# Contiguous first loads, quarters of the key and value chunk between them, no warm-up matmuls, and an earlier place for the row sums

### Which function is being tuned?

```python
h = _rmsnorm(x, norm1_w[layer])
proj = h @ w_in[layer]
qa, ka, va, qb, fb, ib, gb = jnp.split(proj, SPLIT_POINTS, axis=-1)
ya = _swa_sink_attention(qa, ka, va, q_norm_w[layer], k_norm_w[layer], attn_sinks[layer])
yb = _hgrn2(qb, fb, ib, gb, lower_bounds[layer], hgrn_gnorm_w[layer])
x = x + (jnp.concatenate([ya, yb], axis=-1) @ w_out[layer]).astype(x.dtype)
h = _rmsnorm(x, norm2_w[layer])
gate, up = jnp.split(h @ w_gate_up[layer], 2, axis=-1)
x = x + ((jax.nn.silu(gate) * up) @ w_down[layer]).astype(x.dtype)
```

### What does the change do?

The four first chunks and the first x block are laid out in memory part by part, so that each part is one contiguous piece; the key and value chunk is read in quarters, one behind each of the last four parts of F; only the first norm's weights are read first of the constants, the others behind the x block; the seven warm-up matmuls are dropped; and `ss` of the next block stands directly behind `fev` instead of behind I.

```diff
-WARM_UP = 7
+KV_QUARTERS = 4
+WARM_UP = 0
...
         else:
             add(*[("fev", r, p) for p in pairs])
+        if not last:
+            add(("ss", r + 1))
         add(*own.get((r, 1), []))
...
-        if not last:
-            add(("ss", r + 1))
         add(*own.get((r, 3), []))
...
-            sp.dma_start(w_raw[SLOT[name]][:, PART[k]], dram["w"][CHUNKS.index(name), :, PART[k]]).then_inc(first_w_loaded[name][k], 16)
-
-        sp.dma_start(consts[:], dram["consts"]).then_inc(consts_in, 16)
+            sp.dma_start(w_raw[SLOT[name]][:, PART[k]], dram["w_first"][FIRST.index(name), k]).then_inc(first_w_loaded[name][k], 16)
+
+        def load_kv_quarter(q):
+            cols = slice(W_EL // KV_QUARTERS * q, W_EL // KV_QUARTERS * (q + 1))
+            sp.dma_start(w_raw[SLOT["KV"]][:, cols], dram["kv_first"][q]).then_inc(w_loaded[SLOT["KV"]], 16)
+
+        sp.dma_start(consts[:, 0:KT], dram["consts"][:, 0:KT]).then_inc(n1w_in, 16)
...
-                        sp.dma_start(x_raw[s][:, k0:k1, :], dram["xT"][r, :, k0:k1, :]).then_inc(first_x_loaded[part], 16)
+                        sp.dma_start(x_raw[s][:, k0:k1, :], dram["x_first"][k0:k1].rearrange("k p t -> p k t")).then_inc(first_x_loaded[part], 16)
                         for k in range(k0, k1):
                             load_part(FIRST[k // KH], k % KH)
+                            if k >= KH:
+                                load_kv_quarter(k - KH)
+                    sp.dma_start(consts[:, KT:], dram["consts"][:, KT:]).then_inc(consts_in, 16)
```

More of the change, by code:

```diff
@@ L76 @@
 N_SLOTS = 10
-CONST_WIDTH = {"ident": P, "n1w": KT, "gnw": 1, "qk_weight_T": 2, "qk_weight": 2 * ROPE, "sink": N_KV * 4, "lb": 2 * HG,
+CONST_WIDTH = {"n1w": KT, "ident": P, "gnw": 1, "qk_weight_T": 2, "qk_weight": 2 * ROPE, "sink": N_KV * 4, "lb": 2 * HG,
                "rope": (TT + 1) * 2 * ROPE, "penalty": CHUNK}
@@ L476, in build_in @@
     gu_bank = [st_bank] + [misc[(MISC_AT[("h2", 0, 1), ""] + i) % N_MISC] for i in range(N_MISC)]
-    consts_in, causal_in = sem("consts_in"), sem("causal_in")
+    n1w_in, consts_in, causal_in = sem("n1w_in"), sem("consts_in"), sem("causal_in")
     w_loaded = [sem(f"w_loaded{s}") for s in range(N_SLOTS)]
@@ L572, in _ @@
             if kind == "load":
-                load(step[1])
+                if step[1] != "KV":
+                    load(step[1])
             elif kind == "xload":
@@ L589, in _ @@
                         sp.wait_ge(pj_full, proj_done("G", 0))
-                    sp.dma_start(x_raw[s][:], dram["xT"][r]).then_inc(x_loaded[s], 16)
+                    sp.dma_start(x_raw[s][:], dram["xT"][r - 1]).then_inc(x_loaded[s], 16)
             elif kind == "xmload":
@@ L661, in _ @@
         use_table(EXP_TABLE)
-        act.wait_ge(consts_in, 16)
+        act.wait_ge(n1w_in, 16)
         for step in PLAN:
@@ L667, in _ @@
                 s = SLOT[name]
-                act.wait_ge(w_loaded[s], 16 * loads_of_slot(name))
+                act.wait_ge(w_loaded[s], 16 * (KV_QUARTERS if name == "KV" else loads_of_slot(name)))
                 act.activation(w_hi[s][:], w_raw[s][:], ACT.Copy).then_inc(w_hi_ready, 1)
@@ L694, in _ @@
                 r = step[1]
+                if r == 0:
+                    act.wait_ge(consts_in, 16)
                 ps = wait_misc(act, step)
@@ L1173, in in_chunks @@
             return tile[:].rearrange("p h (c s) -> p (h c) s", s=CHUNK)
-        dve.wait_ge(consts_in, 16)
+        dve.wait_ge(n1w_in, 16)
         dve.wait_ge(pool_set, 1)
@@ L1200, in _ @@
                 r = step[1]
+                if r == 0:
+                    dve.wait_ge(consts_in, 16)
                 dve.wait_ge(squared, len(FIRST_X) + r)
@@ L1517, in laid_out @@
         "w": np.stack([chunk(name) for name in CHUNKS]),
+        "kv_first": chunk("KV").reshape(P, KV_QUARTERS, -1).transpose(1, 0, 2),
+        "w_first": np.stack([chunk(name).reshape(P, KH, -1).transpose(1, 0, 2) for name in FIRST]),
         "causal": causal[:, None, :].astype(np.uint32),
@@ L1536, in laid_out @@
         each.append({
-            "xT": np.stack([turned[core - r] if r <= core else empty for r in range(ROUNDS)]),
+            "x_first": turned[core].transpose(1, 0, 2),
+            "xT": np.stack([turned[core - r] if r <= core else empty for r in range(1, ROUNDS)]),
             "x_own": blocks[core].reshape(TT, P, D).transpose(1, 0, 2),
```

### Where does the old version spend its time?

How to read it: one execution, slowest core, us unless ns; L and a number is a source line. 1 busy time by engine, 2 the same in 40 slices (tenths; PEclk the granted TensorE clock), 3 DMA queues, 4 the chain that set the end, 5 groups by cost and what they waited for, 6 DMA issues and landing times.

```text
span 510.7 us, 7593 instructions; the slowest of 8 cores (506.2 to 510.7 us)
## 1 busy us (share of the span) xinstructions
PE 489.6 (96%) x3018; PEld 433.5 (85%) x3018; DVE 316.5 (62%) x478; ACT 271.4 (53%) x447; POOL 21.1 (4%) x34
## 2 busy tenths in 40 slices
PE   3898999998999999989999999999999999999997
PEld 1887899998898999879899888988888888888885
DVE  1586743589668286964856637668774665556613
ACT  2458553557755274666667753665655354535511
POOL 2200000000000003100000010000000000000000
PEclk9999999999999999999999999999999999999999
DMA  6994425020200202010003584653366436644002
GB/s 95 237 336 176 165 97 209 27 82 1 82 2 1 83 2 82 2 64 19 1 2 114 210 294 166 227 185 120 128 249 235 159 119 228 247 164 163 4 1 82
DMA packets 11554, 62.07 MB, mean 122 GB/s; under 512 B 1280, under 2 KB 1792, under 8 KB 4864
## 3 DMA queue, kind: packets, MB, share of 16 engines
q1 hardware_dynamic: 11520, 61.59, 35.4%
HBM read 60.54 MB, written 1.05 MB: 121 GB/s over the span
## 4 chain that ended last, share of the span: by engine, by line
PE 53%; issue 35%; ACT 3%; DMA 2%; POOLq 2%; DVEq 2%; SPq 1%; DVE 1%; POOL 0%; ACTq 0%
PE misc L947 12%; PE pj L878 8%; PE pj L879 8%; PE pj L880 8%; PE misc L948 6%; PE st_bank L947 4%; DMA x_raw<-xT 2%; PE st_bank L948 2%; POOLq L618 2%; SPq L567 1%; DVEq L1227 1%; DVEq L1252 1%; PE st_bank L992 1%; PE misc L1131 1%; PE misc L982 1%
## 5 line engine op out<-in xcount | busy, mean ns | idle before, releaser
L1183 DVE TENSOR_TENSOR w_lo<-w_raw,w_hi 128x2048 fp32r<-128x2048 f32 x44 | 99.6, 2289 | 44.7 <-ACT w_hi L669 44.7
L878 PE MATMUL pj<-x_hi,w_hi 128*128 128x256 f32 x320 | 93.6, 292 | 8.3 <-DVE w_lo L1197 8.2
L947 PE MATMUL misc<-h_lo_hi,w_hi 128*128 128x512 f32 (+1 forms) x272 | 95.3, 395 | 0.0
L879 PE MATMUL pj<-x_lo,w_hi 128*128 128x256 f32 x320 | 91.5, 286 | 0.0
L880 PE MATMUL pj<-x_hi,w_lo 128*128 128x256 f32 x320 | 91.4, 286 | 0.0
L669 ACT ACTIVATE w_hi<-w_raw 128x2048 fp32r<-128x2048 f32 x44 | 82.5, 1904 | 9.2 <-DMA w_raw<-w 9.0
L948 PE MATMUL misc<-h_lo_hi,w_lo 128*128 128x256 f32 (+1 forms) x272 | 75.4, 277 | 0.0
L878 PEld LDWEIGHTS pj<-x_hi,w_hi 128*128 128x128 f32 x320 | 62.3, 195 | 11.2 <-DVE w_lo L1197 10.1
L878 PE MATMUL pj<-w_hi,x_hi 128*128 128x512 f32 (+1 forms) x168 | 64.2, 382 | 1.4 <-DVE f_o L1226 1.4
L880 PE MATMUL pj<-w_hi,x_lo 128*128 128x512 f32 (+1 forms) x168 | 63.0, 375 | 0.0
L879 PE MATMUL pj<-w_lo,x_hi 128*128 128x512 f32 (+1 forms) x168 | 62.9, 374 | 0.0
(11 more groups left out here) (197 smaller groups left out, 736.4 us busy)
## 6 DMA issues: line engine op xcount, KB each, us to landing
w_raw<-w SPq DMA_DIRECT2D x44, 1024.0 KB, 6.8
x_raw<-xT SPq DMA_DIRECT2D x7, 1024.0 KB, 4.8
w_raw<-w SPq DMA_DIRECT2D x16, 256.0 KB, 9.8
x_mid<-x_own SPq DMA_DIRECT2D x1, 1024.0 KB, 5.9
y<-x_mid SPq DMA_DIRECT2D x4, 256.0 KB, 2.2
x_raw<-xT SPq DMA_DIRECT2D x3, 256.0 KB, 10.2
n2w<-n2w SPq DMA_DIRECT2D x1, 512.0 KB, 6.8
x_raw<-xT SPq DMA_DIRECT2D x2, 128.0 KB, 7.6
```

The lines of the kernel that those rows point to most:

```text
L878: pe.matmul(to, still[0], moving[0], start=start, stop=False, skip_group_check=True)
L879: pe.matmul(to, still[0], moving[1], start=False, stop=False, skip_group_check=True)
L947: pe.matmul(halves[:, :, rows], still_hi, h2_both[:, :, k, rows], start=start, stop=False, skip_group_check=True)
L1183: dve.tensor_tensor(w_lo[s][:], w_raw[s][:], w_hi[s][:].bitcast(F32), ALU.subtract).then_inc(w_ready, 1)
```

### How fast was the old version?

| | before |
|---|---|
| time, median of 3 runs | 512.7 us (512.41 to 513.13) |
| time of the profiled execution | 512.84 us |
| its span, slowest core | 510.7 us |
| TensorE matmul busy | 489.6 us (96%) |
| TensorE weight load busy | 433.5 us (85%) |
| VectorE busy | 316.5 us (62%) |
| ScalarE busy | 271.4 us (53%) |
| GpSimd busy | 21.1 us (4%) |
| granted TensorE clock, 8 cores | 0.989 to 1.0 |

### What was predicted before the run?

The prediction took the loads to bound the stretch before 43 us, with TensorE hardly waiting behind it. Its terms, -2 -2 -1.2 +1.5, made about -4 us: 508.5 us, range 503.5 to 513.5.

### Faster or slower?

The edit cost 7.2% of the run time.

| | before | after |
|---|---|---|
| time, median of 6 runs each | 512.91 us | 549.75 us |
| ratio, 95% interval | | 1.072 (1.0689 to 1.075) |
| time of the profiled execution | 512.84 us | 549.53 us |
| its span, slowest core | 510.7 us | 547.4 us |
| its spans over the cores | 506.2 to 510.7 us | 533.6 to 547.4 us |

The change made the kernel 7.2% slower. On cores that kept their clock between the rounds (0.965 or more on average) the spans are 530.1 to 537.9 us over the six executions, some 25 us above those before. In some executions of every kernel here a pair of cores runs for a while at a granted clock of 0.81, and the comparisons leave those executions out where others exist; all six of the changed kernel have such a pair, so its time contains it.

A forecast was written before the change was run, and what follows sets the result against it.

The forecast's parts named there:

- its terms for the start: Before 43 us: -2 for later constants, -2 for contiguous parts, -1.2 for F's earlier evacuation, +1.5 for quarters; about -4 us.
- TensorE should just not wait: Behind F in the rounds: the next block's sums need 11.7 us, F about 11.9 us, so TensorE has no wait.
- The three passes behind the load: Squares, split and reduction of the next block, each at most about one 2.29 us pass of 128 x 2048.
- only idle time as something to win or lose: TensorE is busy for 96% of the span, so only its 21.1 us of idle time can be won.
- The opposite case: VectorE lags, TensorE waits about 1 us in each of six rounds, quarters eat the early gain: near 515 us; slower 0.17.
- Contiguous parts: Loads at the start: contiguous pieces raise the early DMA rate somewhat, for another 1 to 3 us of gain.
- The late constants: Before the first product: moving most constants (173.5 KB) behind x saves about 2 us at 80 GB/s.
- The quarters: Three key and value quarters (0.75 MB) precede F's last part, 2.3 us at 333 GB/s, partly waited for: +1.5 us.
- their early arrival: Earlier key and value weights let VectorE evacuate F sooner, taking most of the projection's 1.41 us wait: -1.2 us.
- The part of F that waited 0.75 us: At the start, F's third last part was said to cost 0.75 us of TensorE idle time.
- the warm-up is worth little: At the start: dropping it costs little, as the first product already runs slowly with it, 0.58 against 0.39 us.
- The row sums' new place moves no work: In the rounds: placing the next block's sums behind F's evacuation was said to move no work; no gain was set.

### Why was the prediction wrong?

The prediction was 508.5 us, a gain of 4 us; the kernel took 549.75 us, a loss of 36.8 us. The main cause is the new place of the row sums: TensorE stands still behind F in each of six rounds until VectorE has reduced the squares of the next block. With that one move undone the kernel took 508.5 us, and with that move alone in the old kernel 552.1 us. That the prediction's 508.5 us is also the time with the sums put back is chance, as its terms for the start were off in both directions.

- **The step that failed: "TensorE should just not wait" for the sums.** It set 11.7 us of load, squares, split and reduction against 11.9 us of F. F (12.1 us in the first round) and the load (4.9 us, issued as F begins) came as priced, but the chain took 15.7 us instead of 11.7. The three passes behind the load were put at 6.9 us, each at the 2.29 us of another pass of 128 x 2048, and took 9.2 us: the reduction alone takes 3.58 us (3.83 us in the kernel before), and squares and split together 5.7 us. And nothing was set for ScalarE's queue: the squares stand behind a copy of a small product that TensorE computes between the two halves of F, and begin 1.6 us after the load has landed, up to 6.4 us after it in later rounds. The waits that came of it were 2.1 to 4.2 us, 20.85 us in sum on a core whose clock kept up between them. With the reduction put ahead of the split on VectorE they fell to 4.82 us and the kernel took 509.6 us, with the sums at their new place. That the queue delays the squares is read from the timeline; no run moved them ahead of the copy.
- **What was left out: what a wait does to the clock.** The prediction took only idle time as something to win or lose, but TensorE's busy time rose by 27.0 us. After each wait TensorE worked at the lower of its two levels, 0.57 granted over the 4 us after a wait of 3.89 us, 0.64 after one of 2.14 us. That is about another 12 us: with unread matmuls in the gap the clock stayed at 1.00, and a core without a stretch at 0.81 had a span of 521.7 us instead of 533.6 us. The Trainium skill (TensorE: Matmul & The Clock Gate, What's actually happening) has an idle TensorE fall back to 1.2 GHz; the trace agrees, with 0.50 to 0.64 granted over the 4 us behind the six waits of core 0.
- **A third part, not explained:** on some pairs of cores the clock stood at 0.81 between the waits, which put the slowest core 13.8 us behind one without it. It went on when the gaps were filled, so it is not the standing still alone. Without it the place of the sums costs 29.2 us: core 0's span grew from 504.4 us with the sums put back to 533.6 us, by 16.0 us of waits and 13.3 us of slower matmuls.
- **The opposite case was named in the right place and far too small:** waits of about 1 us in each of six rounds and 515 us. The waits were two to four times that, and the clock was not in it.
- **The start, forecast at -4 us, gave -4.3 us (508.5 against 512.8, with the sums put back), by luck and by other terms than forecast.** Contiguous parts were to give 1 to 3 us; with the old layouts put back the kernel took 518.9 us, so they give 10.4 us. The late constants were to give 2 us; with the old layouts the first product starts 0.4 us sooner than before, so most of that gain was not seen, though no run put the constants alone back. The quarters were to cost 1.5 us, and their early arrival to save most of the 1.41 us before the key and value projection; with the chunk read whole again the kernel took 505.0 us and that wait was gone as well, so they only cost, some 3 us. (The part of F that waited 0.75 us is its second last, not its third last: two parts of twelve matmuls follow from there. No term hangs on it.) That the warm-up is worth little agrees with a clock of 0.995 or more without it, but no run put it back alone.
- **"The row sums' new place moves no work" missed its one gain.** It took away other waits in the rounds, 4.82 us on core 0 with the sums put back, two of them (1.50 and 0.96 us) for the root of these same sums; that is the most that the move could win by them, against six waits that it made.

### What carries over to other kernels?

Before an in-order engine is made to wait earlier for a result, follow the result's whole chain back through the other engines' queues, and find for each step when it can begin; a sum of durations from the load on is not enough, and each duration is to be read from the row of that very step. A wait of 2 us on TensorE here cost more than 2 us, as the matmuls behind it ran at the lower level of the clock, so many short waits are to be priced with what follows them. When one change has several parts, their effects can hide each other: here one part won 10 us, another lost 3, and a third lost 29 us on a core that kept its clock between the waits and 41 us in the kernel's time.

### What did the runs show of the hardware?

- TensorE fell to the lower level of its clock behind quite short waits: 0.64 over 4 us after 2.14 us of idle time, and 0.58 after 1.40 us in the kernel with the reduction ahead of the split, where 0.51 and 0.75 us left it at 1.00. The length alone does not decide it: 1.50 us of idle time in a round of the kernel with the sums put back left it at 1.00. With 14 bf16 matmuls of 128 x 512 in the gaps it stayed at 1.00 behind all six.
- A granted clock of 0.81, between the two levels, came on neighbouring pairs of cores: in the profiled execution of the changed kernel cores 2 and 3 were at 0.933 and 0.920 on average and cores 0 and 1 of the same die at 0.974 and 0.968. The Trainium skill (TensorE: Matmul & The Clock Gate, Seeing it yourself) tells of a limit on the peak current that holds a whole die at 13/16, which is 0.81, once three of its cores run dense matmuls. The size agrees; that the whole die goes down together does not, and the kernel before runs all eight cores densely at 0.989 or more. A pair of cores at 0.945 or less on average stands in all 16 executions of the three kernels with the long gaps behind F (changed, sums moved alone, gaps filled) and in 10 of the 31 others whose clocks are on record; whether the gaps bring these stretches was not shown.
- Pieces of 128 to 256 KB that lie contiguous in memory came at 174 GB/s from 3 to 6 us, the same pieces as rows of 1 and 2 KB at a stride of 8 KB at 51 GB/s, with the DMA engines about as busy (0.74 and 0.67). The Trainium skill (DMA: Bandwidth & Descriptors, Latency and other measured facts) advises to lay tiles out contiguously where rows lie at a large power of two, with its loss measured from strides of 512 KiB on; the runs here show one at 8 KB. Why the rows come slower at 8 KB was not shown.
- The reduction over a strided view of 128 x 2048 took 3.58 us, a subtraction of two tiles of that size 2.29 us. The Trainium skill (VectorE: DVE Perf Modes, Rules for kernel authors) calls this reduction the slowest operation of VectorE. In the trace of the changed kernel that holds only for this view against the subtraction: a reduction of 128 x 512 to 128 x 4 took 0.69 us, like an operation on two tiles of 128 x 512, and a scan of 128 x 512 took 1.22 us.
